# First norm of a four-layer decoder: squares added on GpSimd in f32, and x of the second tile fetched earlier

### Which function is being tuned?

```python
def rmsnorm(x, g):
    xf = x.astype(jnp.float32)
    y = xf * lax.rsqrt(jnp.mean(xf * xf, axis=-1, keepdims=True) + EPS)
    return (y * g.astype(jnp.float32)).astype(x.dtype)

for l in range(DEPTH):                       # 4 layers, D_MODEL = 1024, D_FF = 2816
    h = rmsnorm(x, norm1_g[l])               # the first norm
    if l < N_A:
        x = x + pool_mixer(h, pool_w[l], pool_scale[l])
    else:                                    # sliding-window attention on a shared K/V
        ...
        x = x + (o @ w_o[j] + b_o[j])
    h = rmsnorm(x, norm2_g[l])               # the second norm
    x = x + conv_ffn(h, ffn_up[l], ffn_conv_w[l], ffn_conv_b[l], ffn_down[l])
    ...
return rmsnorm(x, final_g)
```

### What was edited?

In all tiles but the first, GpSimd adds the squares of the eight chunks to f32 sums (two chunks side by side, `sacc`), and then the two to one bf16 column block `ssum`; TensorE multiplies that by ones once for each half. The generators of the engines are restepped: VectorE starts its products by the gain at the tenth step instead of the sixth and makes 16 of them in 10 steps. In the first tile the steps for the next tile begin at j = 7 instead of 10. The fetch of x of the second tile waits for the fourth up weight, that of the third tile for the second's. The first tile keeps the sums by eight matmuls (`first_norm`, not shown: the old order written out).

```diff
 def early_steps(t, j):
-    if t == 0:
-        return 2 if j > 9 else 0
-    return 1
+    return 1 if t > 0 or 7 <= j < 13 else 0 if t == 0 and j < 7 else 2
...
+        sacc = sb("sacc", [128, 2, 392], F32)
+        ssum = sb("ssum", [128, 392], BF16)
...
 # TensorE
+            def sum_stats(dst, u, sem_full, n):
+                e.wait_ge(sqs, nss.up())
+                e.matmul(dst, lhsT=ones[:], rhs=ssum[:, 0:n], start=True, stop=True).then_inc(sem_full[u.p], 1)
...
+            def early(t):
                 base, a, mid, en = early_geo(t)
                 nA, nB = mid - a, en - mid
-                uA, uB = n1use[t] = B.next(2), B.next(2)
-                yield
+                uA, uB = n1use[t] = B.next(), B.next()
+                nsq.n += 4
+                for _ in range(5):
+                    yield
                 e.wait_ge(dfree[uA.p], uA.pre)
-                e.wait_ge(sq, nsq.up())
-                stats_part(bank(uA, 512 - nA, 512), uA, dfull, sqb(0), nA, 0)
-                yield
-                e.wait_ge(sq, nsq.up())
-                stats_part(bank(uA, 512 - nA, 512), uA, dfull, sqb(1), nA, 1)
-                yield
+                sum_stats(bank(uA, 512 - nA, 512), uA, dfull, nA)
+                for _ in range(3):
+                    yield
                 e.wait_ge(dfree[uB.p], uB.pre)
-                e.wait_ge(sq, nsq.up())
-                stats_part(bank(uB, 0, nB), uB, dfull, sqb(0), nB, 0)
-                yield
-                e.wait_ge(sq, nsq.up())
-                stats_part(bank(uB, 0, nB), uB, dfull, sqb(1), nB, 1)
-                for _ in range(18):
+                sum_stats(bank(uB, 0, nB), uB, dfull, nB)
+                for _ in range(14):
                     yield
...
 # ScalarE, early(t)
                 squares(sqb(0), 0, a, nA)
                 yield
                 squares(sqb(1), 4, a, nA)
-                yield
-                e.wait_ge(dfull[uA.p], uA.f0 + 1)
+                nsa.n += 6
+                yield
+                yield
+                e.wait_ge(sqa, nsa.n - 5)
                 squares(sqb(0), 0, mid, nB)
                 yield
-                e.wait_ge(dfull[uA.p], uA.f0 + 2)
+                yield
+                e.wait_ge(sqa, nsa.n - 3)
                 squares(sqb(1), 4, mid, nB)
-                yield
-                yield
-                e.wait_ge(dfull[uB.p], uB.f0 + 2)
-                root(PS[:, 3584 - nA if joint else 3584:3584 + nB])
-                for _ in range(17):
+                for _ in range(3):
+                    yield
+                e.wait_ge(dfull[uB.p], uB.f0 + 1)
+                root(PS[:, 3584 - nA:3584 + nB])
+                for _ in range(13):
                     yield
...
 # VectorE, early(t, joint)
-                for _ in range(4):
+                for _ in range(8):
                     yield
...
                         z.then_inc(n1s if c < 7 else dfree[u.p], 1)
-                        if joint:
-                            k += 1
+                        k += 1
+                        if joint and k not in (1, 4, 7, 10, 13, 16):
                             yield
...
 # GpSimd
+            def sum_squares(q0, q1, n, read):
+                v0 = q0[:, 0:4 * n].rearrange("p (c t) -> p c t", c=4)
+                v1 = q1[:, 0:4 * n].rearrange("p (c t) -> p c t", c=4)
+                acc = sacc[:, :, 0:n]
+                if nss.n > 0:
+                    e.wait_ge(sqs, nss.n)
+                nss.up()
+                e.wait_ge(sq, nsq.up())
+                e.tensor_tensor(acc, v0[:, 0:2, :], v0[:, 2:4, :], ALU.add).then_inc(sqa, 1)
+                yield
+                e.wait_ge(sq, nsq.up())
+                e.wait_ge(sqa, nad.up())
+                e.tensor_tensor(acc, acc, v1[:, 0:2, :], ALU.add).then_inc(sqa, 1)
+                yield
+                e.wait_ge(sqa, nad.up())
+                e.tensor_tensor(acc, acc, v1[:, 2:4, :], ALU.add).then_inc(sqa, 1)
+                e.wait_ge(sqa, nad.up())
+                if held:
+                    e.wait_ge(*held.pop())
+                e.tensor_tensor(ssum[:, 0:n], acc[:, 0, :], acc[:, 1, :], ALU.add).then_inc(sqs, 1)
+                held.append(read)
+
+            def early(t):
+                base, a, mid, en = early_geo(t)
+                sqb = pool_sq if TILES[t][0] < N_A else attn_sq
+                uA, uB = B.next(), B.next()
+                yield
+                yield from sum_squares(sqb(0), sqb(1), mid - a, (dfull[uA.p], uA.f0 + 1))
+                yield
+                yield from sum_squares(sqb(0), sqb(1), en - mid, (dfull[uB.p], uB.f0 + 1))
+                for _ in range(16):
+                    yield
...
                     e.tensor_tensor(G[:, j, 0:W], F_of(i)[:, 0:W], F_of(i + 1)[:, 0:W], ALU.mult).then_inc(mul, 1)
                     load_w()
+                    for _ in range(early_steps(t, j)):
+                        next(ear, None)
...
 # SyncE
             for i, (a, b) in enumerate(((584, 1316), (1316, 2048))):
-                e.wait_ge(mul, (2, 20)[i])
+                e.wait_ge(*((wfull[3], 16), (xin[4], 16))[i])
                 e.dma_start(out=x_sb[:, :, a + HX:b + HX], in_=xv[:, :, a + HX:b + HX]).then_inc(xin[4 + i], 16)
```

More of the change, by code:

```diff
@@ L425, in build_program @@
         ydn = sem("y_made")
+        sqa = sem("squares_added")
+        sqs = sem("squares_summed")
         mul = sem("gated")
@@ L495, in _, with first_norm @@
             n1use, n2use = {}, {}
-            def early(t, joint):
+            nss = Tick()
+            def sum_stats(dst, u, sem_full, n):
+                e.wait_ge(sqs, nss.up())
+                e.matmul(dst, lhsT=ones[:], rhs=ssum[:, 0:n], start=True, stop=True).then_inc(sem_full[u.p], 1)
+            def first_norm():
+                base, a, mid, en = early_geo(0)
+                nA, nB = mid - a, en - mid
+                uA, uB = B.next(2), B.next(2)
+                for i in range(2):
+                    e.wait_ge(sq, nsq.up())
+                    stats_part(bank(uA, 512 - nA, 512), uA, dfull, pool_sq(i), nA, i)
+                for i in range(2):
+                    e.wait_ge(sq, nsq.up())
+                    stats_part(bank(uB, 0, nB), uB, dfull, pool_sq(i), nB, i)
+            def early(t):
                 base, a, mid, en = early_geo(t)
-                sqb = pool_sq if TILES[t][0] < N_A else attn_sq
                 nA, nB = mid - a, en - mid
-                uA, uB = n1use[t] = B.next(2), B.next(2)
-                yield
+                uA, uB = n1use[t] = B.next(), B.next()
+                nsq.n += 4
+                for _ in range(5):
+                    yield
                 e.wait_ge(dfree[uA.p], uA.pre)
-                e.wait_ge(sq, nsq.up())
-                stats_part(bank(uA, 512 - nA, 512), uA, dfull, sqb(0), nA, 0)
-                yield
-                e.wait_ge(sq, nsq.up())
-                stats_part(bank(uA, 512 - nA, 512), uA, dfull, sqb(1), nA, 1)
-                yield
-                e.wait_ge(dfree[uB.p], uB.pre)
-                e.wait_ge(sq, nsq.up())
-                stats_part(bank(uB, 0, nB), uB, dfull, sqb(0), nB, 0)
-                yield
-                e.wait_ge(sq, nsq.up())
-                stats_part(bank(uB, 0, nB), uB, dfull, sqb(1), nB, 1)
-                for _ in range(18):
+                sum_stats(bank(uA, 512 - nA, 512), uA, dfull, nA)
+                for _ in range(3):
+                    yield
+                e.wait_ge(dfree[uB.p], uB.pre)
+                sum_stats(bank(uB, 0, nB), uB, dfull, nB)
+                for _ in range(14):
                     yield
@@ L825, in _ @@
             e.wait_ge(csetup, 3)
-            for _ in early(0, False):
-                pass
+            first_norm()
             for _ in pool(0):
@@ L830, in _ @@
             for t in range(NT):
-                ear = early(t + 1, True) if t + 1 < NT else iter(())
+                ear = early(t + 1) if t + 1 < NT else iter(())
                 up(t, ear)
@@ L843, in _ @@
             P, B = Ring(3), Ring(2)
-            nln, nla, nzr = Tick(), Tick(), Tick()
+            nln, nla, nzr, nsa = Tick(), Tick(), Tick(), Tick()
             def squares(buf, cs, t0, n):
@@ L853, in root, with first_norm @@
                 e.activation(out=ps, in_=ps, func=AF.Exp, scale=-0.5).then_inc(rr, 1)
-            def early(t, joint):
+            def first_norm():
+                base, a, mid, en = early_geo(0)
+                nA, nB = mid - a, en - mid
+                uA, uB = B.next(2), B.next(2)
+                e.wait_ge(xin[0], 16)
+                squares(pool_sq(0), 0, a, nA)
+                e.wait_ge(xin[1], 16)
+                squares(pool_sq(1), 4, a, nA)
+                e.wait_ge(xin[2], 16)
+                e.wait_ge(dfull[uA.p], uA.f0 + 1)
+                squares(pool_sq(0), 0, mid, nB)
+                e.wait_ge(dfull[uA.p], uA.f0 + 2)
+                root(bank(uA, 512 - nA, 512))
+                e.wait_ge(xin[3], 16)
```

(63 more changed lines are left out.)

### What did one profiled run look like?

The page is one execution under the profiler, slowest core; times in us unless marked ns, Lnnn a source line. Parts: engine busy times, 40 slices in busy tenths (PEclk is TensorE's granted clock), DMA queues, the critical chain, the costliest instruction groups (busy, mean ns, idle before and its releaser), DMA issues.

```text
span 2559.7 us, 43005 instructions; the slowest of 8 cores (2552.9 to 2559.7 us)
## 1 busy us (share of the span) xinstructions
PE 2401.0 (94%) x15896; PEld 1490.8 (58%) x15896; DVE 1710.6 (67%) x2331; ACT 1197.7 (47%) x1395; POOL 657.4 (26%) x662
## 2 busy tenths in 40 slices
PE   2999999999999999988998999899999989999998
PEld 1555665656666656654665566466556656655655
DVE  5666786786886876845584668448556844856673
ACT  2451551632634534545454555536545552655452
POOL 0232341331432422410141034014202400420340
PEclk9899999999999999999999999999999999999999
DMA  5558565564665665653476367447636754683593
GB/s 107 120 82 160 84 114 100 94 119 84 100 120 86 103 110 88 105 94 63 76 113 112 66 103 124 87 79 113 105 67 100 118 98 75 106 149 62 101 156 96
DMA packets 69483, 258.44 MB, mean 101 GB/s; under 512 B 7328, under 2 KB 16800, under 8 KB 66208
## 3 DMA queue, kind: packets, MB, share of 16 engines
q0 software_dynamic: 56736, 237.66, 55.5%
q1 hardware_dynamic: 12544, 18.04, 2.7%
HBM read 484.91 MB, written 8.39 MB: 193 GB/s over the span
## 4 chain that ended last, share of the span: by engine, by line
PE 77%; DVE 10%; ACT 6%; issue 4%; DMA 2%; POOL 1%; DVEq 0%; ACTq 0%; SPq 0%; POOLq 0%
PE ps L733 43%; PE ps L743 17%; PE ps L696 4%; PE ps L614 4%; PE ps L491 2%; PE ps L647 2%; DVE h L1136 2%; PE ps L756 2%; DVE U L1217 2%; DVE ft L1411 1%; DMA wr<-w_up 1%; ACT ft L1065 1%; DVE ft L1413 1%; DVE U L1219 1%; ACT ft L847 1%
## 5 line engine op out<-in xcount | busy, mean ns | idle before, releaser
L733 PE MATMUL ps<-h,wr 128*128 128x342 bf16 (+6 forms) x8448 | 1293.3, 314 | 14.3 <-DVE ft L1413 6.9
L733 PEld LDWEIGHTS ps<-h,wr 128*128 128x128 bf16 x8448 | 824.9, 98 | 474.1 <-issue 33.9
L1065 ACT ACTIVATE ft<-ps,vecs_sb 128x732 f32<-128x732 f32 (+5 forms) x528 | 491.3, 938 | 539.1 <-PE ps L733 538.6
L1631 POOL TENSOR_TENSOR G<-ft 128x732 bf16<-128x732 f32 (+5 forms) x264 | 443.5, 1680 | 798.8 <-DVE ft L1413 700.5
L1411 DVE SCALAR_TENSOR_TENSOR ft<-ps,vecs_sb,ft 128x732 f32<-128x732 f32 (+5 forms) x528 | 502.0, 951 | 190.6 <-ACT ft L1065 189.3
L743 PE MATMUL ps<-G,wr 128*128 128x366 bf16 (+9 forms) x3520 | 543.8, 312 | 0.4 <-DVE x_sb L1420 0.4
L1413 DVE SCALAR_TENSOR_TENSOR ft<-ps,vecs_sb,ft 128x732 f32<-128x732 f32 (+5 forms) x528 | 503.3, 953 | 57.2 <-DVE ft L1411 2.8
L743 PEld LDWEIGHTS ps<-G,wr 128*128 128x128 bf16 x3520 | 336.9, 97 | 196.4 <-issue 15.0
L1420 DVE TENSOR_TENSOR x_sb<-ps,x_sb 128x366 f32<-128x366 f32 (+6 forms) x192 | 99.3, 523 | 300.2 <-PE ps L743 232.6
L1069 ACT ACTIVATE ft<-ft 128x732 f32<-128x732 f32 (+5 forms) x264 | 207.8, 787 | 78.3 <-DVE ft L1413 77.2
L1514 POOL DMA_DIRECT2D wr<-w_up x264 | 153.6, 582 | 319.7 <-PE ps L743 307.0
(11 more groups left out here) (76 smaller groups left out, 1180.5 us busy)
## 6 DMA issues: line engine op xcount, KB each, us to landing
wr<-w_up POOLq DMA_DIRECT2D x264, 512.0 KB, 5.4
wr<-w_down POOLq DMA_DIRECT2D x92, 704.0 KB, 7.6
sw<-w_q POOLq DMA_DIRECT2D x12, 1024.0 KB, 9.3
sw<-w_o POOLq DMA_DIRECT2D x12, 1024.0 KB, 9.0
x_sb<-xT SPq DMA_DIRECT2D x2, 2928.0 KB, 34.7
sw<-w_pool POOLq DMA_DIRECT2D x6, 512.0 KB, 7.8
x_sb<-xT SPq DMA_DIRECT2D x4, 752.0 KB, 10.8
yT<-x_sb SPq DMA_DIRECT2D x16, 170.0 KB, 3.8
```

The source lines that it names most:

```text
L733: z = e.matmul(pair(u, col, col + n), lhsT=uw[:, k, gv, :], rhs=h[:, k, a:a + n], start=k == 0, stop=k == 7)
L1065: e.activation(out=F_of(i)[:, 0:W], in_=pair(u, off + 2, off + 2 + W), func=AF.Identity, bias=vcol("cb", l * 44 + fc), scale=vcol("cw", cw ...
L1631: e.tensor_tensor(G[:, j, 0:W], F_of(i)[:, 0:W], F_of(i + 1)[:, 0:W], ALU.mult).then_inc(mul, 1)
```

### What were the times without the change?

| | before |
|---|---|
| time, median of 3 runs (lowest to highest) | 2559.89 us (2559.19 to 2560.5) |
| profiled execution: its own time / span of the slowest core | 2561.2 / 2559.7 us |
| spans of the 8 cores | 2552.9 to 2559.7 us |
| mean granted TensorE clock of the cores | 0.990 to 0.993 |
| busy TensorE / VectorE / ScalarE / GpSimd | 94% / 67% / 47% / 26% |
| chain that ended last: TensorE / VectorE / ScalarE | 77% / 10% / 6% |
| DMA mean | 101 GB/s |

### What did the forecast say?

The prediction took TensorE to be the bound while the up-projection runs: 2559.9 - 23.6 (matmuls) - 13 (earlier fetch of x) + 4 (GpSimd and VectorE) = 2527.3 us; range 2514 to 2542.

### What happened to the run time?

Run time went down by 0.66%.

The kernel takes 2543.47 us (median of 4 executions, from 2542.72 us) against 2560.19 us before: a ratio of 0.9934, 95% interval 0.9915 to 0.9954, so about 17 us less, where 33 were forecast.

What follows compares the result with a forecast made beforehand.

Steps and rivals of the forecast that it cites:

- The side: The whole kernel: that the change makes it faster, chance 0.92, against 0.03 for the same and 0.05 for slower.
- the mechanism: Up-projection: TensorE is the bound there, so dropping 154 first-norm matmuls shortens its path by 23.6 us.
- 154 x 0.153 = 23.6 us, all on TensorE's path if the others keep up.: Up-projection of later tiles: 14 x 11 first-norm matmuls go, 0.153 us each, saving 23.6 us.
- The new order of the steps: VectorE's gain products at 1.5 instead of 1 a step, 0.9 us, making a step 5.0 us, just full.
- GpSimd's adds: Four adds for each half, priced at 1.74 us each like the gating product; little waiting of TensorE expected.
- The way to a slower kernel by them: Adds far longer than the product, TensorE waiting: 5 us per 11 tiles, 55 us, near 2579 us; slower had chance 0.05.
- "About 13 us" from the earlier fetch of x.: First tile: fetching x before the up stage saves 9.0 us of waits and 4.5 us of slow matmuls.
- The 4 us charged for GpSimd and VectorE together: Cost added to the forecast for GpSimd's adds and VectorE's denser gain products, up to three a step in the first tile.

### Why was the prediction wrong?

The change made the kernel 17 us faster because TensorE has 154 matmuls less in the up stages (an up stage is the 22 up-projection steps of one tile), where it is the bound most of the time. The side was right and the mechanism too; the size was off by half. Summed over stages, each by the median of the cores, 18.6 us came out, of 32.6 forecast. Of the missing 14.0 us, 7.7 are missing in the up stages of tiles 1 to 10, 7.2 in the first up stage, and 4.3 were given back in three down stages (a down stage runs from there to the next tile's up steps); against that stand 4 us of cost that had been charged and 1.3 us won elsewhere.

- **"154 x 0.153 = 23.6 us, all on TensorE's path if the others keep up."** This is the step that failed, and the largest part of the shortfall. In the ten up stages of tiles 1 to 10 it comes to 21.4 us, and the change brought 13.7. ScalarE did not keep up: at the start of each of these stages it squares 1.41 us of x just behind a reload of its table (1.28 us), and copies the next up blocks late, so that VectorE frees their PSUM pair late. The third and fourth steps of the ten stages took 9.2 us more in sum than undisturbed ones. With the first norm begun two steps later, so that squares and table load fall apart, this went to nothing, and the stages of tiles 1 to 3 were 2.35 us shorter each than before the change, the full worth of 14 matmuls. The old matmuls had filled this time: a step with four of them took TensorE 5.60 us in tile 1, more than the 5.23 us in which ScalarE and VectorE get through a step with squares. So with the matmuls left out of the kernel before and nothing added, only 7.7 us came out of these stages, as TensorE alone would have needed 4.97 us and waited for the others. Put back into the changed kernel, they cost 12.8 us.
- **The new order of the steps** was taken as a cost on VectorE. It was worth more than it cost: squares after steps 0, 1, 3 and 5 instead of 0 to 3 let ScalarE catch up. With GpSimd's adds left out, the new order gave 13.5 us in these ten stages against the 7.7 of the matmuls alone.
- **GpSimd's adds**, priced at 1.74 us, took 1.46 to 1.52 in the mean; with them left out, the up stages of tiles 1 to 10 were no shorter, and the first one by 3.8 us. The way to a slower kernel by them, 5 us for each of 11 tiles, had no ground.
- **"About 13 us" from the earlier fetch of x.** This step failed too. The fetch alone shortened the first up stage by 3.5 us. It did away with 3.2 us of waits for up weights; but the two waits for squares, 3.22 and 2.59 us, stayed as they were. Their row named ScalarE, and was read as x not having come. The cause was the order: in the first tile two steps of the norm followed each up step, so TensorE asked for squares that ScalarE could only make behind the same step's Silu. The change brought 7.9 us in that stage, of 15.1 forecast, and set a like wait, 3.53 us for the summed squares; with one step for each up step the stage went on from 124.1 to 118.9 us.
- **Not foreseen: 4.3 us given back** in the down stages of tiles 6 to 8. There TensorE waits 1.7 to 2.9 us in the attention and the K/V projection, before as after; after the change its granted clock fell behind these waits, and matmuls ran slow for some microseconds. Of these 24 stages, three on each of 8 cores, 1 was over 0.5 us above the median of the kernel before in that kernel, and 23 after the change; with the 14 matmuls a tile put back it was 7, with the matmuls left out of the kernel before 15, and with the stages moved 5 us earlier 16 of 18 on six cores. So the missing matmuls bear on it, but they do not decide it alone: with the first norm two steps later they were missing too, and tiles 7 and 8 had the longer time in 1 of 16 stages, against 16 of 16 after the change. By which rule the clock decides is left open.
- **The 4 us charged for GpSimd and VectorE together** came out in the first up stage alone: the 3.8 us for the adds, and waits of TensorE for VectorE of 0.32 to 0.75 us in its last steps, with three products in a step. In the other stages the waits behind VectorE came from ScalarE, and later steps with gain products took no longer than others.

### What carries over to other kernels?

Work taken off the engine that is the bound is worth its full time only at the steps where no other engine is nearly full: price the next engine's loop at that very step, with its table loads, before multiplying the count by the mean. When a wait's releaser is an engine, ask what that engine was behind, data or order; fetching earlier helps only the first. And count the distance between a producer and the in-order engine that asks for its result in steps of the engine that is the bound: two steps of a generator made after the same up step left no time between them here.

### What did the runs show of the hardware?

The same wait of TensorE, 1.8 us, was followed by a granted clock of 0.77 and 0.66 in two windows of 3 us in the kernel after. It was followed by 1.00 with eight matmuls in place of each one in the up stages ahead, but also by 1.00 without them, when the first norm came two steps later. Eight matmuls of the K/V projection behind a wait of 2.93 us took 2.72 us instead of 1.46, at a granted clock of 0.50: the lower of the two levels, 1.2 and 2.4 GHz. The Trainium skill (TensorE: Matmul & The Clock Gate, section "What's actually happening") says that the gate follows how busy the array has been of late; the trace agrees in part, as putting the matmuls back took the longer down stages from 23 of 24 to 7, but 14 matmuls more or less do not settle it. It also says that the chip's window runs freely; moving the stages by 5 us did not move or end the slow stretches here, which no run explains.
